# Modulation weights in chunks of four row blocks by 1024 columns, folded for two chunks at a time

### What is the reference?

```python
def first_block(x, c, ctx, c_ctx, mod_w, mod_b, ...):
    h = x + grid_pos_embed(n_lat).astype(x.dtype)[None]
    hc = ctx
    m = jnp.split((jax.nn.silu(c) @ mod_w[l] + mod_b[l])[:, None, :], N_MOD, axis=-1)
    mc = jnp.split((jax.nn.silu(c_ctx) @ mod_w[l] + mod_b[l])[None, None, :], N_MOD, axis=-1)
    h = half_ffn(h, m[0], m[1], m[2], ffn_w_gate[l, 0], ffn_w_up[l, 0], ffn_w_down[l, 0])
    ...

def hyena_kernels(l, w1, b1, fr1, w2, b2, fr2, w3):
    t, z = hyena_pos_features(l)
    h = jnp.sin(fr1 * (z @ w1 + b1))
    h = jnp.sin(fr2 * (h @ w2 + b2))
    h = (h @ w3).astype(jnp.float32).reshape(l, HYENA_ORDER, 2, B_WIDTH)
    ...
    return kern / (jnp.sum(jnp.abs(kern), axis=0, keepdims=True) + HYENA_L1_EPS)
```

### What does the change do?

A chunk holds row blocks 0 to 3, or 4 to 7, of the 1024 columns of one modulation part, instead of all eight row blocks of 512 columns. An even chunk starts the sums in two PSUM banks and an odd chunk ends them; after an odd chunk VectorE copies both banks, and the folds of a pair of chunks are issued together behind the products of the next even chunk.

```diff
-    out = column_chunks(mod, [(a, a + CH) for a in range(0, N_MOD * D, CH)])
+    out = [mod.rearrange("(k p) n -> p k n", p=P)[:, a:a + 4, m * D:(m + 1) * D] for m in range(N_MOD) for a in (0, 4)]
...
             for n in range(18):
                 dve.wait_ge(ring.used, n + 1)
-                if n >= 2:
-                    dve.wait_ge(folded, n - 1)
-                dve.tensor_copy(rows[:, n % 2, :], ps[:, 5 + n % 2, :]).then_inc(rows_out, 1)
+                if n % 2:
+                    if n >= 3:
+                        dve.wait_ge(folded, n // 2)
+                    for half in range(2):
+                        dve.tensor_copy(rows[:, half, :], ps[:, 5 + half, :]).then_inc(rows_out, 1)
...
-            dve.wait_ge(folded, 18)
+            dve.wait_ge(folded, N_MOD)
...
-            def fold_rows(n):
-
-                pe.wait_ge(rows_out, n + 1)
-                for m in range(4 * n, 4 * n + 4):
-                    ins = pe.matmul(ps[:, 0, 2 * m:2 * m + 2], rows[:, n % 2, (m % 4) * P:(m % 4 + 1) * P], fold[:],
-                                    start=True, stop=True)
+            def fold_rows(part):
+
+                for half in range(2):
+                    pe.wait_ge(rows_out, 2 * part + half + 1)
+                    for j in range(4):
+                        m = 8 * part + 4 * half + j
+                        ins = pe.matmul(ps[:, 0, 2 * m:2 * m + 2], rows[:, half, j * P:(j + 1) * P], fold[:],
+                                        start=True, stop=True)
                 ins.then_inc(folded, 1)
 
             for n in range(18):
+                part, low = divmod(n, 2)
                 ring.arrived(pe, n)
-                if n >= 2:
-                    pe.wait_ge(rows_out, n - 1)
-                w = ring.view(n, DT, CH)
-                for k in range(DT):
-                    g = k % 4
-                    ins = pe.matmul(ps[32 * g:32 * g + 32, 5 + n % 2, :], silc[:, k, :], w[:, k, :],
-                                    start=(k < 4), stop=(k >= 4))
+                if n >= 2 and not low:
+                    pe.wait_ge(rows_out, n)
+                w = ring.view(n, 4, D)
+                for half in range(2):
+                    for g in range(4):
+                        ins = pe.matmul(ps[32 * g:32 * g + 32, 5 + half, :], silc[:, 4 * low + g, :],
+                                        w[:, g, half * CH:(half + 1) * CH], start=not low, stop=bool(low))
                 ins.then_inc(ring.used, 1)
-                if n:
-                    fold_rows(n - 1)
+                if n >= 2 and not low:
+                    fold_rows(part - 1)
                 if 0 <= n - FILTER_FROM < filters.STEPS:
                     filters.products(pe, n - FILTER_FROM)
-            fold_rows(17)
+            fold_rows(N_MOD - 1)
```

### What did one profiled run look like?

The page is one execution under the profiler, slowest core; times in us unless marked ns, Lnnn a source line. Parts: engine busy times, 40 slices in busy tenths (PEclk is TensorE's granted clock), DMA queues, the critical chain, the costliest instruction groups (busy, mean ns, idle before and its releaser), DMA issues. The chain is left out here.

```text
span 2842.0 us, 30561 instructions
## 1 busy us (share of the span) xinstructions
PE 2412.2 (85%) x12817; PEld 1650.1 (58%) x12817; DVE 1073.5 (38%) x2183; ACT 602.6 (21%) x1001; POOL 51.2 (2%) x135
## 2 busy tenths in 40 slices
PE   5889999799664789959867899899698678999996
PEld 2358888689663689947864443334278654433342
DVE  2333235446556345642763321111227633111112
ACT  0142234445220034621210110111112101100110
POOL 0000000000330000000000000000000000000000
PEclk8989999999887899979989899999899898999998
DMA  9832232225201054443003899999740038999996
GB/s 337 320 130 89 83 118 82 89 89 178 104 1 45 1 177 150 164 140 114 25 15 144 339 430 430 430 430 430 285 150 30 16 124 340 430 430 430 431 430 253
DMA packets 131286, 599.25 MB, mean 211 GB/s; under 512 B 11708, under 2 KB 24326, under 8 KB 105734
## 3 DMA queue, kind: packets, MB, share of 16 engines
q1 hardware_dynamic: 129990, 591.96, 52.4%
q10 hardware_dynamic: 1152, 5.24, 0.5%
HBM read 594.03 MB, written 3.15 MB: 210 GB/s over the span
## 5 line engine op out<-in xcount | busy, mean ns | idle before, releaser
L138 DVE TENSOR_TENSOR n_w_low<-weights,n_w_high 128x512 fp32r<-128x512 f32 (+1 forms) x376 | 250.2, 668 | 356.9 <-ACT n_w_high L132 356.6
L151 PE MATMUL ps<-n_NH,n_w_high 128*128 128x256 f32 (+1 forms) x1056 | 345.3, 327 | 18.0 <-DVE n_w_low L138 17.8
L151 PE MATMUL ps<-n_NL,n_w_high 128*128 128x256 f32 (+1 forms) x1056 | 344.0, 326 | 0.0
L151 PE MATMUL ps<-n_NH,n_w_low 128*128 128x256 f32 (+1 forms) x1056 | 343.9, 326 | 0.0
L132 ACT ACTIVATE n_w_high<-weights 128x512 fp32r<-128x512 f32 (+1 forms) x376 | 229.4, 615 | 385.7 <-PE ps L151 384.4
L2502 PE MATMUL ps<-more,XT 128*64 128x512 f32 x1120 | 296.0, 594 | 11.0 <-DMA weights<-in_moe_w_up 7.2
L2502 PE MATMUL ps<-weights,XT 128*64 128x512 f32 x928 | 255.6, 598 | 7.9 <-DMA weights<-in_moe_w_up 7.3
L151 PEld LDWEIGHTS ps<-n_NH,n_w_high 128*128 128x128 f32 x1056 | 201.9, 191 | 37.0 <-DVE n_NL L405 16.6
L151 PEld LDWEIGHTS ps<-n_NH,n_w_low 128*128 128x128 f32 x1056 | 201.8, 191 | 16.4
L151 PEld LDWEIGHTS ps<-n_NL,n_w_high 128*128 128x128 f32 x1056 | 201.9, 191 | 16.1
L2502 PEld LDWEIGHTS ps<-more,XT 128*64 128x64 f32 x1120 | 93.0, 137 | 171.0 <-issue 170.5
(11 more groups left out here) (531 smaller groups left out, 3389.5 us busy)
## 6 DMA issues: line engine op xcount, KB each, us to landing
more<-in_moe_w_up SPq DMA_DIRECT2D x38, 2048.0 KB, 31.7
more<-in_moe_w_down SPq DMA_DIRECT2D x38, 2048.0 KB, 28.4
weights<-in_moe_w_gate SPq DMA_DIRECT2D x32, 2048.0 KB, 29.2
more<-in_moe_w_gate SPq DMA_DIRECT2D x32, 2048.0 KB, 30.9
weights<-in_moe_w_up SPq DMA_DIRECT2D x26, 2048.0 KB, 29.5
weights<-in_moe_w_down SPq DMA_DIRECT2D x26, 2048.0 KB, 29.1
weights<-in_w_in SPq DMA_DIRECT2D x20, 2048.0 KB, 8.3
weights<-in_mod_w SPq DMA_DIRECT2D x18, 2048.0 KB, 16.9
```

The lines of the kernel that those rows point to most:

```text
L138: dve.tensor_tensor(low, self.source(q), high.bitcast(F32), ALU.subtract).then_inc(self.low_ready, 1)
L151: ins = pe.matmul(out, a, b, start=(first and i == 0), stop=(last and i == 2))
```

### What were the times without the change?

| | |
|---|---|
| time, median of 3 | 2843.98 us |
| the profiled execution, its time | 2843.73 us |
| the profiled execution, its span | 2842.0 us |
| mean granted TensorE clock | 0.928 |
| TensorE matmul busy over the span | 2412.2 us (85%) |
| loads of modulation weights | 18 of 2048 KB, median 16.9 us from issue to landing |
| DMA over the span | 599.25 MB, 211 GB/s |

### What was expected?

DMA was taken to bound the stage until the fifth chunk, TensorE from 59 us; -2.5 (loads) + 3.7 (folds) + 0.8 (end), about +2 us on 2843.98, less a little for clock, gave 2845.5 us, range 2839.5 to 2850.5.

### Faster or slower?

The kernel needs nearly the same time, 0.35% more.

The changed kernel took 2855.57 us (median of 6 runs, 2848.63 to 2860.94) against 2844.74 us before; the ratio is 1.0035, with a 95% interval of 1.002 to 1.0049. A second set of 11 runs beside the experiments gave 2850.43 us and a ratio of 1.0021 (1.0011 to 1.0031), so by these ratios it is slower by some 6 to 10 us. (On the chip of the second set the kernel before took 2846.86 us, median of 35 runs; the two medians there are 3.6 us apart.) The profiled execution is the quickest of the first six: 2848.63 us, with a span of 2846.9 us (2842.0 before). Its mean granted clock is 0.926 (0.928 before), and TensorE's matmul busy time is 2416.2 us (2412.2 before).

The account below looks back on a forecast made before the run.

Parts of the forecast that it names:

- no change that matters: Whole kernel: 2845.5 us forecast against 2843.98; chance of same 0.7, faster 0.14, slower 0.16.
- the clock term: Modulation stage: the earlier start may give back a little in clock, taken off the total of about +2 us; no size given.
- the opening premise: Whole kernel: the change acts only in the modulation stage, which ends near 155 us.
- The sum: Modulation stage: -2.5 us for loads, +3.7 for folds, +0.8 at the end, about +2 us on 2843.98.
- longer stretches at half clock: TensorE at two waits for taps and 41 to 63 us: with no gain from DMA, about 2851 us; slower, chance 0.16.
- The gain of the loads: Up to the fifth chunk: 4 KB runs bring 2 MB in 4.95 us instead of 5.4, starting it about 2.5 us earlier.
- The exposed folds: Three folds moved out of waits to even chunks: 3 x 0.92 = 2.8 us, plus 0.9 for one at half clock.
- The term for the end of the stage: Stage's end: the last two folds, 1.95 us together, wait for a 0.69 us copy formerly covered; about +0.8 us.
- The range: Whole kernel: forecast time between 2839.5 and 2850.5 us.

### Why was the prediction wrong?

The prediction held that faster loads and newly exposed folds would nearly cancel, at 2845.5 us and no change that matters. The changed kernel took 2855.57 us, 1.0035 of before, and 1.0021 (1.0011 to 1.0031) in a second set. Chunks are counted from one below; "even" and "odd" go by the number in the code, which starts at zero, so the sixth, eighth and fourteenth chunk are odd ones.

- **The main cause, as far as the edits show it, is where the paired folds stand: behind even chunks, outside the waits of the filter.** Before, a fold stood behind every chunk's products; behind the sixth chunk it filled the time until the filter's sine was ready, and behind the eighth and fourteenth it fell into the wait for the normalised taps. With the folds in pairs behind even chunks TensorE waited 1.61 us for the sine behind the sixth chunk (none before) and 4.71 us for the normalised taps behind the eighth and fourteenth (3.66 before, at both), and did 16 fold passes behind each even one. Pairing alone, with the old loads, took 1.0014 of before (1.0005 to 1.0024). With loads, copies and pairs as in the change, and only the folds put behind the odd chunks, the time was 0.9997 of before (0.9979 to 1.0015), with the first product of the feed-forward layer behind the stage 3.27 us earlier than in the changed kernel's first profile. That last kernel was measured on another chip than the changed one, and the two intervals overlap. With the new loads and one fold behind every chunk the ratio was 1.0013 (1.0001 to 1.0024). So a small cost of the new loads by themselves is not excluded.
- **The step that failed is the clock term, and with it the opening premise that the change acts only in the modulation stage.** The sum came to about +2 us without the clock and took off "a little that the earlier start may give back in clock". In the two profiles the stage passed on 1.00 and 4.04 us, which is near that sum, but the spans were 4.9 and 8.0 us longer: from 200 to 1050 us both fell back another 3.0 and 3.1 us with the same work as before, at a granted clock of 0.92 against 0.93. At the first such place, near 545 us, the same 16 products took 8.59 us before and 10.15 us in the changed kernel:

```profile
543.63 8.59 PE L387 MATMUL ps<-SG,ones 128*128 128x512 f32 x16 [4.70 <-ACT SG L365]
```

```profile
544.38 10.15 PE L392 MATMUL ps<-SG,ones 128*128 128x512 f32 x16 [4.70 <-ACT SG L370]
```

- **Inside the stage the clock took with one hand and gave with the other.** The products of the taps behind the sixth chunk took 6.00 and 7.19 us in the changed kernel's two profiles and 3.70 in that of before. They started 2.31 us earlier, as the faster loads promised, and the seventh chunk started at 67.07 us in both kernels. But the sixth chunk's products took 1.92 us instead of 3.15 in the first profile, and the mean clock of 0 to 160 us was 0.87 before and 0.88 and 0.85 in the changed kernel. So the clock explains the 3 us between its two profiles, and not the 1.00 us of the first. The prediction named longer stretches at half clock as the way to the slower side, at 2851 us, but as the less likely one. It missed the new wait for the sine: before, the taps' products stood right behind the sixth chunk's fold with no waiting, so a wait could be expected where the fold left. Filling that wait and the one for the fifth chunk with seven matmuls that nobody reads, with the folds left where the change puts them, gave a clock of 0.92 in 58 to 70 us (0.72 and 0.53 without), 0.91 over 0 to 160 us and a time of 0.9989 of before (0.9973 to 1.0006): a higher clock can pay for the loss.
- **The gain of the loads was over-estimated.** They moved 410 GB/s and not 424, against 387 before, and the fifth chunk started 1.73 us earlier and not 2.5; five loads at 5.4 less 4.95 us, the prediction's own figures, make 2.3. The packet overhead in the Trainium skill, "DMA: Bandwidth & Descriptors", section "Why small descriptors are slow (HBM only)", about 3 cycles for each packet beside one for each 32 bytes, gives an estimate of 2.3% for 4 KB against 2 KB ((64 + 3) / 64 over (128 + 3) / 128). The loads of this case differ by 5.9% (410 to 387), and the measurement decides.
- **The exposed folds were right in place, and one of the three was mis-sized.** From the thirteenth chunk to the fourteenth the changed kernel takes 7.46 us against 6.57 us before: 0.89 us, the fold that the wait for the normalised taps used to hide (0.92 was predicted). Behind the seventh chunk the pair took 1.95 us against 1.05, which is as predicted too. Behind the fifth, where 0.92 us and 0.9 more for half clock were put down, the pair took 2.28 us against 1.87 for the single fold, 0.41 more, since the clock rose there. Put behind odd chunks, the folds went back into the waits (2.83 us left of 4.71). That kernel both hides the folds and covers the sine's wait, so it doesn't price the two apart.
- **The term for the end of the stage was right in size and missed what hides it.** A longer tail of copies and folds was put at +0.8 us. The vectors were ready 5.66 us behind the start of the eighteenth chunk against 4.72, which is 0.94 more. But in the old kernel the stage ended on the store of the filter's spectra, 2.50 us behind the vectors. Two more copies in front of the vectors there, 0.9 us together, left the start of the next stage 7.17 us behind the eighteenth chunk, against 7.22 without them. In the changed kernel the store landed 4.4 us after its issue and not 5.5, the vectors were the last, and the next stage began 6.72 us behind the eighteenth chunk: 0.50 us sooner than before, where 0.8 later was predicted. Why the store was faster no run here shows.
- **The range was too narrow for another reason as well.** The old kernel's own profile was a lucky one: with its modulation stage untouched up to the last fold, another profile had the taps' products at 5.16 us instead of 3.70 and its ninth chunk 2.16 us later. A sum from one profile carries such an error, here as large as the sum.

What stays open is how the 6 to 10 us divide, and whether the 3 us behind the stage come from the change. The first profile is of the quickest run of its set, 6.94 us under the median, so the larger part of that set's loss lies in runs without a profile. The profiles of the new loads with one fold behind every chunk and of the filled waits lose those 3 us as well, and the 16 products near 545 us took 10.20 and 10.14 us there; with pairing alone and in the old kernel with two copies more they took 8.54 and 8.60 us and nothing was lost up to 1050 us, and with the folds behind odd chunks 9.16 us and about 1 us was lost. The old kernel with two copies more and the folds behind odd chunks lose over 3 us later, near 2050 us. Whether the change makes the unfavourable course likelier, or chance put it into these profiles, no run here tells apart.

### What carries over to other kernels?

Work that stands in front of a wait costs no time as long as it fits into the wait: before it is batched or moved, look at what follows it in the program order of TensorE and whether that would now wait. Batch it into the slots that have a wait to hide it, and look at the last one: with the folds behind the odd chunks the eighteenth chunk started 6.14 us earlier in the profile than with the even ones, but the first product of the next layer only 3.27 us, as a pair of folds then delayed the last copies. Before a term is put on a stage's tail, find what ends last there; in the old kernel it was a store that no row of TensorE showed. And a sum over one stage leaves out what the granted clock does behind it: here 3 of the 4.9 and 8.0 us of the profiles.

### What did the runs show of the hardware?

- The same eight passes at the same place, the taps' products behind the sixth chunk, took between 3.70 and 7.19 us in eight profiles, with the granted clock. In the first profile of the changed kernel the clock was full up to 61 us and fell behind a wait of 1.61 us; in the second it was at half at 59 to 61 us, before a wait of 0.90 us was over; and in one kernel it fell with no wait right in front (5.50 us). No rule for when it falls comes out of these. Every clock record in the traces is full or half, never between, as the Trainium skill, "TensorE: Matmul & The Clock Gate", Part 1, says of the gate; 0.72 for 12 us is a mixture.
- Seven matmuls without use left the changed kernel quicker, by ratios taken in two sets on two chips: from 1.0021 (1.0011 to 1.0031) of before to 0.9989 (0.9973 to 1.0006).
- The same 16 products near 545 us took from 8.54 to 10.20 us in eight profiles, long after the stage in which the kernels differ.
- Loads of 2 MB in runs of 4 KB moved 410 GB/s, in runs of 2 KB 387, and the DMA share of 16 engines was over 1.0 in both.
